# Last convolution states taken from PSUM columns, and row tiles transposed by TensorE: one step of a two-layer hybrid decoder

## The edit

`xT` is no longer written by DMA. TensorE transposes the 8 blocks of a bf16 row tile against the identity into one PSUM bank, and ScalarE copies the bank to `xT` (steps `e` in ScalarE's order, `T` in TensorE's). The transposes stand between the tiles of `wo` and of the second down product, and between the first products of the next stage. In a last group the extra `token_major` products are gone: ScalarE copies the last two columns of each up product from PSUM into columns of `stc`, VectorE forms the mixer's two columns there, and once per layer one f32 transpose of 96 columns turns them into rows, which two DMAs store. The first group's sample states are computed as before.

```diff
+WO_ACT = 'r0 s0 r1 s1 c0 r2 s2 c1 e0 r3 s3 c2 e1 r4 c3 s4 e2 r5 e3 s5'
+UP_PE = 'i0 i1 T4 i2 T5 i3 i4 T6 i5 T7 i6 i7'
+UP_ACT = 'i0 c4 r6 e4 s6 r7 c5 i1 e5 i2 c6 e6 s7 i3 e7 i4 i5 i6 i7'
+DN_ACT = 'r0 s0 r1 s1 c0 r2 s2 e0 c1 r3 s3 e1 c2 r4 s4 e2 c3 r5 s5 e3 c4 r6 s6'
+QKV_PE = 'q0 q1 T5 q2 q3 T6 k0 T7 v0 v1 v2 v3'
+QKV_ACT = 'e4 q0 c5 r7 q1 e5 q2 c6 s7 q3 e6 k0 e7'
...
+FIRST = 'T0 T1 T2 T3 q0 q1 q2 q3 k0 v0 v1 v2 v3 T4 T5 T6 T7 q4 q5 q6 q7 k1 v4 v5 v6 v7 T8 q8 q9 q10 q11 k2 v8'
...
         def build_xT(grp, n, t):
 
-            w.wait_ge(*self.xT_in[t].after(grp.gi, n))
+            gi = grp.gi
+            if self.cast_on_vector(grp, n, t):
+                w.wait_ge(*dve.after('xb', gi, n, t))
+            elif n:
+                w.wait_ge(*act.after('xb', gi, n, t))
+            else:
+                w.wait_ge(*dve.after('identb'))
+                w.wait_ge(*self.xb_in[t % 5].after(gi, t))
+            p = take(act.after('xT', gi, n, t), 'xT', gi, n, t)[:].bitcast(BF16)
+            xb = self.x_bf16(n, t)
+            for kc in range(8):
+                r = e.transpose(p[:, kc * 128:(kc + 1) * 128], xb[:, kc * 128:(kc + 1) * 128], self.identb[:])
+            r.then_inc(*pe.inc('xT', gi, n, t))
...
-                elif what == 'mc' and grp.state_out:
+                elif what == 'mc' and grp.fold:
...
+                    if t == nt - 1 and (ch, kc) == (1, 0):
+                        build_xT(grp, 2 * l + 1, nt - 5)
...
+                if 4 <= t < nt - 1:
+                    build_xT(grp, 2 * l + 1, t - 4)
...
-                if grp.state_out and (j, which, h) == (j0 + nj - 1, 'g', nh - 1):
+                if grp.fold and (j, which, h) == (j0 + nj - 1, 'g', nh - 1):
                     for part in 'ag':
                         p = take(act.after('us', gi, l, j0, part), 'us', gi, l, j0, part)
...
+                    if hf == 1 and l < L - 1 and t >= 3:
+                        build_xT(grp, 2 * l + 2, t - 3)
+                    if hf == 1 and l == L - 1 and t < 8 and gi + 1 < len(self.groups):
+                        build_xT(self.groups[gi + 1], 0, t)
+                    if grp.last and (hf, t) == (1, 0):
+                        w.wait_ge(*act.after('state', gi, l, 21, 'g', 1))
+                        p = take(act.after('states', gi, l), 'states', gi, l)
+                        e.transpose(p[0:96, 0:128], self.stc[:], self.identf[:]).then_inc(*pe.inc('states', gi, l))
...
+        def take_xT(grp, n, t):
+            gi = grp.gi
+            w.wait_ge(*pe.after('xT', gi, n, t))
+            e.copy(self.xT[:, :, t * 128:(t + 1) * 128],
+                   ps('xT', gi, n, t)[:].bitcast(BF16).rearrange("p (k t) -> p k t", k=8)).then_inc(*act.inc('xT', gi, n, t))
...
+                elif h == 1:
...
+                    e.copy(self.stc[:, 0:88].rearrange("p (r c) -> p r c", r=2)[:, :, col], p[:, cols - 2:cols]).then_inc(
+                        *act.inc('state', gi, l, j, which, h))
...
+                            e.tensor_tensor(self.stc[:, 88:96].rearrange("p (r c) -> p r c", r=2)[:, :, i], src[:, cols - 2:cols],
+                                            scv[:, cols - 2:cols], ALU.mult).then_inc(*dve.inc('mc_col', gi, l, i))
...
-        def transpose_x(grp, n, t):
...
-            e.dma_start_transpose(out=self.xT[:, :, t * 128:(t + 1) * 128], in_=self.x_bf16(n, t)).then_inc(
-                *self.xT_in[t].inc(gi, n))
```

More of the change, by code:

```diff
@@ L116, in mixer_steps @@
     return out
[L122 to L134, removed]
+WO_ACT = 'r0 s0 r1 s1 c0 r2 s2 c1 e0 r3 s3 c2 e1 r4 c3 s4 e2 r5 e3 s5'
[4 more added lines that the diff above has]
+QKV_ACT = 'e4 q0 c5 r7 q1 e5 q2 c6 s7 q3 e6 k0 e7'
+END_ACT = 'r0 s0 e0 r1 s1 e1 r2 s2 e2 r3 s3 e3 r4 s4 e4 r5 s5 e5 r6 s6 e6 e7 r7 s7'
+WO_ACT9 = WO_ACT + ' c4 r6 s6 e4'
+UP_PE9 = 'i0 i1 T5 i2 T6 i3 i4 T7 i5 T8 i6 i7'
+UP_ACT9 = 'i0 c5 r7 e5 s7 r8 c6 i1 e6 i2 c7 e7 s8 i3 e8 i4 i5 i6 i7'
+DN_ACT9 = DN_ACT + ' e4 c5 r7 s7'
+QKV_PE9 = 'q0 q1 T6 q2 q3 T7 k0 T8 v0 v1 v2 v3'
+QKV_ACT9 = 'e5 q0 c6 r8 q1 e6 q2 c7 s8 q3 e7 k0 e8'
+END_ACT9 = END_ACT + ' r8 s8'
+FIRST = 'T0 T1 T2 T3 q0 q1 q2 q3 k0 v0 v1 v2 v3 T4 T5 T6 T7 q4 q5 q6 q7 k1 v4 v5 v6 v7 T8 q8 q9 q10 q11 k2 v8'
 def steps(text):
@@ L150, in early, with qkv_order @@
     return i // 2, 'ag'[i % 2], 0
[L153 to L157, removed]
+def qkv_order(grp, l, act):
+    if grp.gi == 0 and l == 0:
+        return steps(FIRST.replace('T', 'e') if act else FIRST)
+    first = (QKV_ACT9 if act else QKV_PE9) if grp.nt == 9 else QKV_ACT if act else QKV_PE
+    if l == 0:
+        first = 'q0 q1 q2 q3 k0 v0 v1 v2 v3'
     out = steps(first) + steps('q4 q5 q6 q7 k1 v4 v5 v6 v7')
-    return out + (steps('q8 q9 q10 q11 k2 v8') if nt == 9 else [])
+    return out + (steps('q8 q9 q10 q11 k2 v8') if grp.nt == 9 else [])
 def up_order(nt, hf):
@@ L279, in alloc @@
         self.o0w = self.o0T.rearrange("p (g h q t) -> p g h q t", g=2, h=4, q=16)
+        self.stc = self.stg1[:, 0:96]
         self.sfst = self.tb[:, 8:10, :].rearrange("p a b -> p (a b)").bitcast(F32)
@@ L296, in alloc @@
         self.xb_in = [count("xb_in%d" % i, 16) for i in range(5)]
-        self.xT_in = [count("xT_in%d" % t, 16) for t in range(9)]
         self.y_out = [count("y_out%d" % t, 16) for t in range(9)]
@@ L334, in make_pieces @@
                 add(win(C_SB, 512), ('sb', gi, l, 3))
-                end = ('mc', gi, l) if grp.state_out else ('sh', gi, l, 3)
+                end = ('mc', gi, l) if grp.fold else ('sh', gi, l, 3)
                 add(win(C_SC, 512), end)
@@ L388, in cast_on_vector @@
     def cast_on_vector(self, grp, n, t):
-        return t == grp.nt - 1 and n < 2 * L
+        return t == grp.nt - 1 and 0 < n < 2 * L
     def end_of_use(self, what, *ev):
@@ L515, in mixer @@
             wq, wkv = self.wview(n, 0, 8, 512), self.wview(n + 1, 0, 8, 256)
-            for what, i in qkv_order(nt, False, l == 0):
+            for what, i in qkv_order(grp, l, False):
+                if what == 'T':
+                    build_xT(grp, 2 * l, i)
+                    continue
                 half = i if what == 'k' else i // 4
-                for t in range(4 * half, min(4 * half + 4, nt)):
-                    build_xT(grp, 2 * l, t)
+                w.wait_ge(*act.after('xT', gi, 2 * l, min(4 * half + 3, nt - 1)))
                 if what == 'q':
@@ L721, in up @@
                 w.wait_ge(*self.w_in_slot[(n + k) % NSLOT].after(n + k))
-                for t in range(4 * h, min(4 * h + 4, nt)):
-                    build_xT(grp, 2 * l + 1, t)
+                w.wait_ge(*act.after('xT', gi, 2 * l + 1, min(4 * h + 3, nt - 1)))
                 wv = self.wview(n + k, 0 if which == 'a' else 8 * nj * 128, 8, nj * 128)
@@ L743, in ffn @@
                 if hf == 0:
-                    for i in range(8):
-                        up(*early(i))
+                    for what, i in steps(UP_PE9 if grp.fold else UP_PE):
+                        if what == 'T':
+                            build_xT(grp, 2 * l + 1, i)
+                        else:
+                            up(*early(i))
                 for item in up_rest(nt, hf):
@@ L817, in norm_step @@
                 cast_x(grp, n, t)
+            else:
+                take_xT(grp, n, t)
         def evict(grp, unit, *ev):
@@ L834, in mixer @@
                     w.wait_ge(*self.wd_saved[i].after(l - 1, 1))
-            for what, i in qkv_order(nt, True, l == 0):
+            for what, i in qkv_order(grp, l, True):
                 if what == 'q':
@@ L979, in up @@
                         *act.inc('edge', gi, l, j, which, h))
+                elif h == 1:
+                    if l > 0:
+                        w.wait_ge(*pe.after('states', gi, l - 1))
+                    elif gi > 1:
+                        w.wait_ge(*pe.after('states', gi - self.ngrp, L - 1))
+                    else:
+                        w.wait_ge(*self.st_out[1].after('us', 0, L - 1, UP_PIECES[1][-1][0], 1))
+                    e.copy(self.stc[:, 0:88].rearrange("p (r c) -> p r c", r=2)[:, :, col], p[:, cols - 2:cols]).then_inc(
+                        *act.inc('state', gi, l, j, which, h))
                 if which == 'g':
@@ L984, in up @@
                 j0, nj = next(pc for pc in UP_PIECES[0] + UP_PIECES[1] if pc[0] <= j < pc[0] + pc[1])
-                if grp.state_out and (j, which, h) == (j0 + nj - 1, 'g', grp.nh - 1):
+                if grp.fold and (j, which, h) == (j0 + nj - 1, 'g', grp.nh - 1):
                     for part in 'ag':
@@ L1003, in ffn @@
                     finish()
+                if hf == 1 and grp.last:
+                    w.wait_ge(*pe.after('states', gi, l))
+                    w.wait_ge(*self.stage_before['states', gi, l])
+                    e.copy(self.stg0[0:96, 0:128], ps('states', gi, l)[0:96, 0:128]).then_inc(*act.inc('states', gi, l))
                 if hf == 1 and l < L - 1:
@@ L1007, in ffn @@
                 elif hf == 1:
```

(66 more changed lines are left out.)

5 lines of the change are left out of this document (2 added, 3 removed).

## The computation

```python
def causal_dwconv(x, w, past):
    T = x.shape[1]
    xp = jnp.concatenate([past.astype(x.dtype), x], axis=1)
    y = w[0] * xp[:, 0:T]
    for k in range(1, CONV_W):
        y = y + w[k] * xp[:, k:k + T]
    return y, xp[:, -(CONV_W - 1):]
...
    h = x @ w_in
...
    cz, new_conv = causal_dwconv(sc * sh, mixconv_w, past)
...
    merged = (gates[:, :, 0] * (attn @ p_attn) + gates[:, :, 1] * (gm @ p_gmlp)
              + gates[:, :, 2] * (scv @ p_conv))
...
    up = x @ w_up
    c, new_past = causal_dwconv(up, conv_w, past)
    c = c + conv_b
    a, g = jnp.split(c, [D_FF], axis=-1)
    return (jax.nn.silu(g) * a) @ w_down, new_past
...
        x = layer_norm(ALPHA * x + m, ln1_g[l], ln1_b[l])
        f, nf = conv_ffn(x, ...)
        x = layer_norm(ALPHA * x + f, ln2_g[l], ln2_b[l])
```

## Baseline

| | |
|---|---|
| time, median of 3 runs | 4635.15 us (4631.34 to 4635.72) |
| profiled execution, its own time | 4640.94 us |
| its span on the slowest core | 4639.2 us (cores 4618.4 to 4639.2) |
| TensorE matmul busy | 4298.0 us (93%) |
| VectorE busy | 2913.7 us (63%) |
| ScalarE busy | 1943.2 us (42%) |
| GpSimd busy | 1230.7 us (27%) |
| mean granted TensorE clock, slowest core | 0.971 of full speed |
| chain that ended last | TensorE 74%, VectorE 11%, issue 6%, ScalarE 3%, DMA 2%, SyncE's queue 2% |
| TensorE idle before L461, released by the transposes `xT<-tb` | 113.5 us of 121.4 us |

### One profiled run, no edit

The page is one execution under the profiler, slowest core; times in us unless marked ns, Lnnn a source line. Parts: engine busy times, 40 slices in busy tenths (PEclk is TensorE's granted clock), DMA queues, the critical chain, the costliest instruction groups (busy, mean ns, idle before and its releaser), DMA issues.

```text
span 4639.2 us, 72958 instructions; the slowest of 8 cores (4618.4 to 4639.2 us)
## 1 busy us (share of the span) xinstructions
PE 4298.0 (93%) x22930; PEld 2066.7 (45%) x22930; DVE 2913.7 (63%) x4878; ACT 1943.2 (42%) x3987; POOL 1230.7 (27%) x1987
## 2 busy tenths in 40 slices
PE   5896998997998999989999999989999899989998
PEld 2443554453454444434444444444444444444444
DVE  1646676647685575664856656854866656665657
ACT  2323464324454244532643335632544325542444
POOL 1012342013341033400542023400432014410234
PEclk9998999998999999999999999999999999999999
DMA  9499666479563242212425142212425132221321
GB/s 158 83 182 174 121 128 108 89 155 174 108 145 107 78 132 76 66 47 81 126 82 148 58 122 80 73 58 76 130 86 149 60 112 87 71 56 71 119 81 55
DMA packets 354367, 476.92 MB, mean 103 GB/s; under 512 B 173974, under 2 KB 279806, under 8 KB 335494
## 3 DMA queue, kind: packets, MB, share of 16 engines
q0 software_dynamic: 166736, 295.99, 27.4%
q1 hardware_dynamic: 187254, 176.27, 14.4%
HBM read 427.95 MB, written 95.62 MB: 113 GB/s over the span
## 4 chain that ended last, share of the span: by engine, by line
PE 74%; DVE 11%; issue 6%; ACT 3%; DMA 2%; SPq 2%; POOL 1%; DVEq 0%; POOLq 0%; ACTq 0%
PE pb L472 28%; PE pb L461 26%; PE pb L738 13%; PE pb L481 4%; DVE lnst L1068 2%; SPq L1572 1%; DVE x_tok L1296 1%; PE pb L671 1%; DVE tf L1164 1%; ACT L828 1%; DVE tb L1235 1%; ACT tb L885 1%; DMA xT<-tb 1%; DMA wr<-p_gmlp 1%; PE pb L576 1%
## 5 line engine op out<-in xcount | busy, mean ns | idle before, releaser
L461 PE MATMUL pb<-xT,wr 128*128 128x512 bf16 (+1 forms) x6352 | 1401.1, 380 | 121.4 <-DMA xT<-tb 113.5
L472 PE MATMUL pb<-xT,wr 128*128 128x512 bf16 (+1 forms) x5760 | 1207.3, 364 | 44.8 <-DVE tf L1164 17.3
L461 PEld LDWEIGHTS pb<-xT,wr 128*128 128x128 bf16 x6352 | 619.0, 99 | 853.9 <-issue 154.9
L472 PEld LDWEIGHTS pb<-xT,wr 128*128 128x128 bf16 x5760 | 534.4, 99 | 648.9 <-issue 79.4
L738 PE MATMUL pb<-ar 128*128 128x512 bf16 x2904 | 634.8, 380 | 16.1 <-POOL ar L1483 14.9
L933 ACT ACTIVATE tb<-pb,prm 128x512 bf16<-128x512 f32 (+1 forms) x432 | 255.4, 649 | 743.9 <-PE pb L472 739.5
L1388 POOL DMA_DIRECT2D wr<-wscr x198 | 110.0, 556 | 1461.6 <-PE pb L472 771.3
L738 PEld LDWEIGHTS pb<-ar 128*128 128x128 bf16 x2904 | 283.3, 98 | 361.7 <-issue 26.9
L969 ACT ACTIVATE tf<-pb,prm 128x512 f32<-128x512 f32 x480 | 373.6, 781 | 159.0 <-PE pb L461 137.3
L1315 DVE SCALAR_TENSOR_TENSOR tf<-pb,prm,tf 128x511 f32<-128x511 f32 x480 | 357.3, 744 | 99.8 <-ACT upc L978 86.0
L1430 POOL TENSOR_TENSOR x_tok<-x_tok,lnbc 128x1024 f32<-128x1024 f32 x132 | 310.1, 2358 | 403.5 <-DVE lnst L1078 349.3
(11 more groups left out here) (154 smaller groups left out, 4220.9 us busy)
## 6 DMA issues: line engine op xcount, KB each, us to landing
wr<-wscr POOLq DMA_DIRECT2D x108, 1024.0 KB, 5.2
wr<-wscr POOLq DMA_DIRECT2D x72, 768.0 KB, 4.5
wscr<-wr SPq DMA_DIRECT2D x36, 1024.0 KB, 5.5
wr<-w_up POOLq DMA_DIRECT2D x40, 512.0 KB, 11.5
wscr<-wr SPq DMA_DIRECT2D x24, 768.0 KB, 4.8
ar<-wdscr POOLq DMA_DIRECT2D x12, 1536.0 KB, 9.7
x_tok<-xp SPq DMA_DIRECT2D x32, 512.0 KB, 4.7
y_p<-x_tok SPq DMA_DIRECT2D x32, 512.0 KB, 4.7
```

The lines of the kernel that those rows point to most:

```text
L461: r = e.matmul(p[:, 0:cols], lhsT=wv[:, kc, c0:c0 + 128], rhs=xT[:, kc, h0:h0 + cols], start=(kc == 0), stop=(kc == 7))
L472: r = e.matmul(ps[h][:, 0:cols], lhsT=wv[:, kc, c0:c0 + 128], rhs=src(kc, h0, cols), start=(kc == 0), stop=(kc == nk - 1))
```

## Expected

TensorE, busy for 93% of the span, was taken to bound the kernel: 4635 - 25 (work) - 68 (waits) + 10 (new stops) = 4552, put at 4548 us for freed DMA time, range 4505 to 4595 us.

## On the chip

Run time stayed within half a per cent, down by 0.34%.

The changed kernel takes 4616.6 to 4622.4 us where the kernel before, timed beside it, takes 4631.3 to 4639.8 us: a ratio of 0.9966, with a 95% interval of 0.9950 to 0.9982. It is faster, by some 16 us, and lies outside the predicted range of 4505 to 4595 us.

A forecast was written before the change was run, and what follows sets the result against it.

The forecast's parts named there:

- TensorE's work: First step, TensorE's own matmul time: falls by about 20 us, perhaps 30; entered as 25 us in the sum.
- 104 us of products removed: Extra products in the last groups (2 groups, 2 layers): about 26 us per layer pass, 104 us for the four.
- 82 us of transposes added: 132 row tiles with 8 TensorE transposes each, 1056 at 0.078 us: 82 us of added work.
- the product of 512 columns: Extra products of the last groups: 16 matmuls of 512 columns per layer pass at 0.279 us, 4.5 us.
- The waits: Second step, TensorE's idle time for transposes by DMA: some 60 to 75 us back; 68 us in the sum.
- the 113.5 us: TensorE's idle time for transposes by DMA before the change, over 90 us of it in the first group.
- 60 to 75 us back: Idle time TensorE was to regain in all from waits for DMA transposes; entered as 68 us in the sum.
- 10 us of new stops: Added time on TensorE, which now waits in order for casts and for PSUM banks: 10 us.
- what "remains": Outside the start: layer norm of the fourth and eighth tile, now followed by a transpose and ScalarE copy; no separate size.
- only some 20 us: Later groups: TensorE waited only some 20 us in all, so little is to be had there.
- The prediction's slower case: Layer norm chain holds up transposes in TensorE's order: 16 stages, 12 us each, 192 us, giving 4694 us; slower by over 0.2%: 0.06.

## Afterwards

### Why the prediction was wrong

**The main cause.** The change is two changes that work against each other. Taking the states from PSUM columns, alone, took 71 us off by the ratio of its runs (0.9846, interval 0.9802 to 0.9890; 4557.9 us in the quicker run). Transposing the row tiles on TensorE, alone, brought the kernel to 4701.9 us, 62 us more than before: it adds 67 us of matmul work, as a whole, to the engine that bounds the kernel, and gives back 5 us of its idle time. Together they leave 16 us (0.9966).

**TensorE's work, right.** The forecast was 104 us of products removed and 82 us of transposes added, so 20 to 30 us less. The groups of the trace show 94.8 us removed and 84.8 us added; more than half of the 9 us missing from the first is the product of 512 columns, priced at 0.279 us and gone at 0.197 (12.6 us for 64). The engine's whole busy time fell by 16 us on the slowest core and by 23 us on the mean of the cores, as forecast. The two halves timed alone, 82 to 84 us less and 67 us more, are each smaller than their groups, since the groups overlap: all of them summed to 4643.7 us in the kernel before, in which the engine was busy for 4298.0.

**The waits, wrong; this is the step that failed.** The prediction took the 113.5 us in which TensorE stood idle behind transposing DMAs, saw over 90 us of it in the first group, and counted on 60 to 75 us back, less 10 us of new stops: 58 us in its sum. TensorE's idle time went from 341.2 to 338.6 us on the slowest core, and on the mean of the cores it rose, from 327.5 to 339.6 us. By place:

- At the start the first product begins at 22.9 us and not at 39.8, and 17 us came back; what remains there is the load of the rows (21.2 us of waits), not that of the weights, which it had named.
- Ahead of the first group's up products, where 17.6 and 26.0 us were seen, little came back: 12.6 and 20.1 us are left, and in the two stretches from `wo` to the down product TensorE's idle time went from 67.0 to 59.2 us. The wait for the transposes was only the last of two holds that ended at nearly the same time. GpSimd issues four loads of up weights in the middle of the layer norm's outputs and sat there in both kernels; in the second layer it began the sixth tile's output at 1096.0 us before and 1096.5 us after. With one load (two of the four issues) moved behind the layer norm in that group, the two waits for the sixth tile fell from 12.6 and 20.1 to 1.9 and 2.3 us, the idle time of the two stretches to 39.4 us, and the kernel took 4602.8 us. The prediction left some 45 of the 113.5 us for weights and for what "remains", the layer norm of the fourth and eighth tile, but priced neither, and it did not look at GpSimd's order.
- In the six passes of the later groups the prediction saw "only some 20 us" to be had. There the idle time between `wo` and the down product rose, from 28.3 to 48.1 us. Before, TensorE ran through `wo` with four pairs of PSUM banks; now each transpose takes a pair, and TensorE waits for VectorE in `wo` and for casts in front of the transposes. With half of the statistics left out of the layer norm, 27 us less of VectorE's work in these stretches, the idle time fell to 34.5 us and the kernel took 4608.0 us; with the bank that each transpose leaves unused given to the next, it fell to 39.9 us there, but the down products lost more. So VectorE's layer norm and the banks each hold a part; what shares the rest was not settled. The 10 us for new short stops were half of what came up here alone.

**The way to the other side.** The prediction's slower case was that transposes in the middle of TensorE's order are held up by the layer norm at each of the 16 stages, by 12 us each, which makes 192 us. Such stops came, but small: of 74.8 us ahead of the transposes, 21.2 were for the rows' first load and 32.7 for the two places where GpSimd sat in an issue, which leaves some 20 us for all other stages. The transposes alone did make the kernel slower, but by their work (67 us) and not by their stops.

**Which path is faster.** In the Trainium skill, "VectorE: DVE Perf Modes", section "The three transpose paths", a 128 by 128 bf16 transpose stands at 390 ns on TensorE and 1309 ns by DMA, and the section "Rules for kernel authors" says to use TensorE where PSUM will do. The trace agrees that TensorE is quicker, with other numbers: a transposing matmul passes in 226 ns, eight of them, a row tile, take 0.61 us back to back and ScalarE's copy 1.0 us, while by DMA a row tile landed a median of 3.3 us after its issue. The rule does not ask whose time is spent: taking the transposes off the DMA queue gave TensorE 5 us of idle time back, and doing them cost it 67 us.

### What to carry to other kernels

An idle wait that ends with one releaser is worth only the distance to the next hold: before it is counted as gained, follow the same data one step back on every engine and read when they would have released it, above all where an engine mixes DMA issues with arithmetic in one order. Work moved onto the engine that bounds the kernel is paid for there (67 us here), while the wait that it is to remove may merely change its name. Where a change has two parts, time each alone.

### What the runs showed of the hardware

GpSimd's issue of loads that cast f32 to bf16 was not free. Two in a row took 1.81 us, and the arithmetic followed at once; of four in a row the fourth began 16.1 us after the third had ended in the second layer (8.9 us in the first), with no event in the profile to release it; these two are the halves of one weight piece, and the program has no wait between them. In the Trainium skill, "DMA: Bandwidth & Descriptors", section "SWDGE vs HWDGE vs iDMA", GpSimd itself computes the descriptors of such a DMA and appends them to rings that the DMA engines drain. That the gap is a wait for room there would fit, but no run here shows it.

A long wait cost TensorE more than its length. Right behind the waits of 11.2 and 12.6 us its granted clock was 0.50 of full speed, the lower of its two levels (1.2 and 2.4 GHz): 8 products of 512 columns took 3.57 us, where otherwise they took 1.89, and 8 transposes 1.01 us. With the one load moved, behind a wait of 1.9 us, the clock was 1.00 and 8 transposes took 0.61 us.
